# Two hybrid decoder layers on eight cores: the first unit's inputs loaded together, weight casts spread over the program, light units later, residual steps spaced out

## The chip, the cores and the metric

The kernel runs on the 8 cores of one Trainium2 chip. Each core works on half of one sequence of the batch and shares nothing with the others. The metric is the device time of one launch in microseconds (us), that of the slowest core. Engines are TensorE (PE; its weight loads are PEld), VectorE (DVE), ScalarE (ACT), GpSimd (POOL) and SyncE (SP). Transfers are issued by SP (queue q1, "hardware_dynamic") and by POOL (queue q0, "software_dynamic"), and all of them run on the core's 16 DMA engines.

## What is computed

Two layers, each of this form (x is 4 x 2048 x 2048 in float32; the input projection has 6016 columns, cut into 13 groups here):

```python
h = rms_norm(x, pre_w)
za, zb, zc, zd, gate = jnp.split(h @ w_in, SPLITS, axis=-1)
ya = rwkv7_mixer(token_shift(za, mu), ...)      # delta-rule state, carried along the sequence
yb = swa_sink_attention(zb, sinks)              # window 128, grouped queries, ALiBi
yc = pool_mixer(zc, pool_w, pool_scale)
yd = spatial_gating(zd, sgu_norm_w, sgu_w, sgu_b)
y = jnp.concatenate([ya, yb, yc, yd], axis=-1) * jax.nn.silu(gate)
return x + rms_norm(y @ w_out, post_w)
```

## The kernel before

**Units.** The sequence is cut into blocks of 512 tokens. A unit is (layer, block, full): `UNITS` (line 24) lists eight of them, and unit n means its n-th entry. A full unit does everything; a light unit (full = 0) only carries the recurrent state of layer 1 through a block whose output this core does not need, and unit `LAST_LIGHT` also computes the few columns that the next block looks back at. Dense matmuls are issued in chunks: a chunk is 16 accumulating matmuls (128 output columns by 512 tokens, or the reverse), and chunks come in weight groups (X, A0 to A3 with 3 chunks each; GA, GB, GC, Q, C, GD, VD, U with 4; the output projection O0 to O3 with 4). A full unit runs X, A0 to A3, then O0 to O3 of the full unit before it, then GA to U: 63 chunks, except unit 0, which has no O groups and 47 chunks. After the last unit come the O groups of unit 7.

**Order of work.** `schedule()` writes one list `SCHED` for all engines. Time in it is counted in slots, two for each chunk (h = 0 and h = 1), and every other piece of work is put at a slot: "na"/"nb"/"nt" (normalise one of four 128-token tiles of x and transpose it into `hT`, from 30 slots before the unit's first chunk, every 6 slots), "pp" to "rh" (RWKV), "as" to "ao" (attention), "fo" (residual) and so on. Each engine walks the list in order and waits on semaphores, so one late item holds everything behind it on its engine.

**Weights.** The weights lie in DRAM in float32. `cast` (line 1177) is a POOL DMA that copies one group from DRAM to DRAM (`wsc_in`, `wsc_out`) as bfloat16: 34 of them, 5 issued at the start (`pool_prog`, line 1187) and one at every third chunk after that (`CAST_AT`), in the order of `casts`. `w_load` (line 1328) is an SP DMA that brings a group from there to one of two buffers `wbuf`, issued when the group two before it has been used: 1.57 MB for a 3-chunk group, 2.10 MB for a 4-chunk group. Every unit loads all its groups again.

**x.** `x_load` (line 1353) brings one 128-token tile (1.05 MB) to the only buffer `xt`, and is issued when ScalarE has read the tile before it. `act_na` (line 741) squares and sums it, `act_nb` (line 753) scales it into `xn`.

**Residual.** `dve_fo` (line 1156) computes x + norm(y w_out) for half a token tile, eight steps (i, h) for a unit. `schedule()` puts them at `pos[u, "O3", i] + 1 + h`, next to the O3 chunks. The x values come to `xr` (two halves, 0.52 MB each) by `res_load` (line 1405), and `sp_fo` (line 1413) waits for a step, issues its store, and then the load of the step after it, which waits for the store of two steps before:

```python
        m = 2 * i + h + 1
        if 2 <= m < 8:
            res_load(q, u, m)
```

The output of the O chunks waits in the `hT` buffer of the next unit; `xr` shares its memory with `zc`, which the C chunks write.

Of the kernel before, what the change touches and what calls it, by code (L numbers as in the profile page):

```python
# [9 lines left out]
AF = mybir.ActivationFunctionType  # L10
# [3 lines left out]
D = 2048  # L14
# [6 lines left out]
L = 2  # L21


UNITS = [(0, 0, 1), (0, 1, 1), (1, 0, 0), (0, 2, 1), (1, 1, 0), (0, 3, 1), (1, 2, 1), (1, 3, 1)]
NU = len(UNITS)
LAST_LIGHT = 4


GIN = [("X", 3), ("A0", 3), ("A1", 3), ("A2", 3), ("A3", 3), ("GA", 4), ("GB", 4), ("GC", 4), ("Q", 4), ("C", 4),
# [32 lines left out]
CB = {}  # L62
# [121 lines left out]
WGS = []  # L184
# [23 lines left out]
def schedule():  # L208
    pos, base = {}, {}
    t = 0  # L210
    for k, (n, u, g, c) in enumerate(CHUNKS):
        base.setdefault(n, t)
        pos[u, g, c] = t + 1
        t += 2
    at = {}

    def put(s, *item):
        at.setdefault(max(int(s), -1), []).append(item)

    busy = 0  # L220
    for u, (l, b, full) in enumerate(UNITS):
        b0 = base[u]
        late = u > 0 and not UNITS[u - 1][2]
        n0, ns = (b0 - 22, 5) if late else (b0 - 30, 6)
        if u == 0:
            n0, ns = -1, 0
        for i in range(4):
            put(n0 + ns * i, "na", u, i)
            put(n0 + ns * i + 2 if u else -1, "nb", u, i)
            for h in range(2):  # L230
                put(n0 + ns * i + 4 + h if u else -1, "nt", u, i, h)
# [24 lines left out]
        for g in range(4):
            put(pos[u, "C", g] + 1, "pw", u, g)
            put(pos[u, "C", g] + 4, "pm", u, g)
        gs = max(rend + 2, pos[u, "C", 3] + 6)
        for p in range(4):  # L260
            for k in range(4):
                put(gs + 3 * p + k, "gn", u, p, k)
        for i in range(4):
            t = pos[u, "Q", 3] + 2 + 6 * i
            for cc in range(2):
                put(t + cc, "as", u, i, cc)
                put(t + 2 + cc, "av", u, i, cc)
            put(t + 5, "ao", u, i)
        put(pos[u, "Q", 3] + 2 + 18 + 6, "ac", u)
        for i in range(4):  # L270
            put(pos[u, "VD", i] + 1, "sv", u, i)
            put(pos[u, "VD", i] + 2, "sw", u, i)
        for g in range(4):
            put(pos[u, "U", g] + (0 if (u, g) == (NU - 1, 3) else 2), "sg", u, g)
        for i in range(4):
            for h in range(2):
                put(pos[u, "O3", i] + 1 + h, "fo", u, i, h)
    seq = list(at.pop(-1, []))
    for k, (n, u, g, c) in enumerate(CHUNKS):
# [31 lines left out]
def build():  # L311
# [6 lines left out]
    x_d = din("x", [SEQ, D])  # L318
# [16 lines left out]
    def sb(stk, name, shape, dt=F32):  # L335
        return stk.enter_context(nc.sbuf_tensor("sb_" + name, list(shape), dt))
# [90 lines left out]
    p_sg, v_sg, g_sg = sig("pe_sgu"), sig("dve_sgu"), sig("pool_sgu")  # L427
    v_out, g_out = sig("dve_out"), sig("pool_out")
    d_cst, d_small = sig("dma_const", 16), sig("dma_small", 16)
    d_x, d_sgub = sig("dma_x", 16), sig("dma_sgub", 16)  # L430
    d_w = [sig("dma_w%d" % i, 16) for i in range(2)]
    d_xr = [sig("dma_res%d" % i, 16) for i in range(2)]
    d_o = [sig("dma_out%d" % i, 16) for i in range(2)]
    d_pw = [sig("dma_postw%d" % i, 16) for i in range(2)]
    casts = [(0, g) for g, _ in GIN] + [(0, "O%d" % m) for m in range(4)]
    l1 = ["X", "A0", "A1", "A2", "A3", "C", "GA", "GB", "GC", "Q", "GD", "VD", "U"]
    casts += [(1, g) for g in l1 + ["O%d" % m for m in range(4)]]
    d_cast = {lg: sig("dma_cast%d%s" % lg, 16) for lg in casts}

    EMPTIED = {"nt": [v_nrm], "pp": [a_pre, v_pre], "rw": [v_rw], "ru": [a_rw], "rh": [v_rw, a_rw], "gn": [v_gn, a_gn],  # L440
# [66 lines left out]
    def pe_ck(q, e, it):  # L507
# [3 lines left out]
        if h == 0:  # L511
            q.wait_ge(a_ck, ("free", kk - 2))
            q.wait_ge(v_ck, ("free", kk - 2))
            j = WI[u, g]
            q.wait_ge(d_w[j % 2], j)
            if g[0] == "O":
                q.wait_ge(v_gn, ("y", u, 3))
                q.wait_ge(v_att, ("y", u, 3))
                q.wait_ge(v_pl, ("y", u, 3))
                q.wait_ge(v_sg, ("y", u, 3))  # L520
            else:
                q.wait_ge(v_nrm, (u, 3, 1))
# [217 lines left out]

    def act_na(q, e, it):
        _, u, i = it
        q.wait_ge(d_x, (u, i))
        t = NT.index((u, i))
        if t:
            q.wait_ge(p_nrm, NT[t - 1] + (1,))
        o0 = 4 * (t % 4)
        for h in range(2):
            sl = slice(h * 1024, (h + 1) * 1024)
            e.activation(out=xn[:, sl], in_=xt[:, sl], func=AF.Square, scale=D ** -0.5, accum_out=sm[:, o0 + h:o0 + h + 1])\  # L750
                .then_inc(*a_nrm.hit((u, i, "ss", h)))

    def act_nb(q, e, it):
        _, u, i = it
        t = NT.index((u, i))
        q.wait_ge(g_nrm, (u, i))
        q.wait_ge(a_nrm, (u, i, "ss", 1))
        for h in range(2):
            sl = slice(h * 1024, (h + 1) * 1024)
            e.activation(out=xn[:, sl], in_=xt[:, sl], func=AF.Identity, scale=sm[:, 4 * (t % 4) + 3:4 * (t % 4) + 4])\  # L760
                .then_inc(*a_nrm.hit((u, i, "xn", h)))

    def act_ck(q, e, it):
# [311 lines left out]
    def dve_as(q, e, it):  # L1075
        _, u, i, cc = it
        q.wait_ge(a_att, ("e", u, i, cc, 1))
        lo = CB["E"][0] + cc * 1024
        e.tensor_tensor(out=pexp[cc][:, :], in0=pexp[cc][:, :], in1=cb[:, lo:lo + 1024], op=ALU.mult).then_inc(*v_att.hit(("p", u, i, cc)))

    def dve_av(q, e, it):
# [97 lines left out]
        u = 0 if l == 0 else 6  # L1179
        q.e.dma_start(out=wsrc(u, g, 1)[0], in_=wsrc(u, g, 0)[0]).then_inc(*d_cast[l, g].hit("done"))  # L1180

    CAST_AT = {}
    for _n in range(len(casts)):
        if _n >= 5:
            CAST_AT[3 * (_n - 5)] = _n

    def pool_prog(q):
        e = q.e
        for n, (o_, i_) in enumerate(((wua, wua_d), (poolw, poolw_d), (wsT, wsT_d))):
            flat = o_[:].rearrange("p l n -> p (l n)") if n == 0 else o_[:].rearrange("p l g n -> p (l g n)")  # L1190
            e.dma_start(out=flat, in_=i_[:, :]).then_inc(*d_small.hit("all"))
        for n in range(5):
            cast(q, n)
        for i, tl in enumerate((Hf, Hb, carry, kx, va, hist)):
            e.memset(tl[:], 0.0).then_inc(*g_set.hit(i))
        e.memset(eb[:], 1.0).then_inc(*g_set.hit("eb"))
# [131 lines left out]
    def w_load(q, j):  # L1328
        if j >= len(WGS):
            return  # L1330
        u, g = WGS[j]
        if j > 1:
            q.wait_ge(p_ck, WGS[j - 2] + (LASTC[WGS[j - 2]],))
        q.wait_ge(d_cast[UNITS[u][0], g], "done")
        src, w = wsrc(u, g, 1)
        q.e.dma_start(out=wbuf[j % 2][:, 0:16 * w], in_=src).then_inc(*d_w[j % 2].hit(j))

    def sp_prog(q):
        e = q.e
        for nm, o_, i_ in (("cb", cb, cb_d), ("cf", cf, cf_d), ("pcol", pcol, pcol_d)):  # L1340
            e.dma_start(out=o_[:], in_=i_[:, :]).then_inc(*d_cst.hit(nm))
        e.dma_start(out=es[:, :], in_=sink_d[0:1, :].partition_broadcast(128)).then_inc(*d_cst.hit("sink"))
        for nm in ("cb", "cf", "pcol"):
            d_cst.mark(nm)
        for it in SCHED:
            SP_AT[it[0]](q, e, it)
        for k in range(2):
            q.wait_ge(d_o[k], ("o", FULLS[-1], 3, k))
# [157 lines left out]
```

## Time and profile before

| | before |
|---|---|
| time, median of 3 runs | 2832.4 us (2829.76 to 2833.37) |
| the profiled execution's own time | 2824.2 us |
| its span (first to last instruction, slowest core) | 2822.6 us |
| spans of the 8 cores | 2794.3 to 2822.6 us |
| busy: PE, DVE, ACT, POOL | 1963.8, 1175.4, 973.9, 412.2 us |
| DMA packets, bytes | 45184, 379.33 MB |

All rows below are of core 6, the slowest. Busy time is a mean over stages that have different limits, so the table alone does not say what bounds the kernel; the views by stage do. A cast is counted in the bytes it writes (2 bytes for each element), though it reads twice as many.

### The profile page before, as it was taken

The numbers are of one execution on the slowest core, as the hardware profiler recorded it, in microseconds if no ns is written. First come the engines' busy times: TensorE is split into PE (matmuls) and PEld (weight loads), VectorE is DVE, ScalarE is ACT, GpSimd is POOL, SyncE is SP. The second block draws the span as 40 slices with busy tenths as digits, with TensorE's granted clock in tenths as the row PEclk, the third lists the DMA queues.
The fourth block names the chain that finished last, engine by engine and source line by source line (L and its number), as shares of the span: only waits on it lengthen the run. The fifth ranks groups of instructions, "written<-read, shape, count | busy, mean of one in ns | idle before, by whom it ended". The sixth has DMA issues, their size and how long they took to land.

```text
span 2822.6 us, 55631 instructions; the slowest of 8 cores (2794.3 to 2822.6 us)
## 1 busy us (share of the span) xinstructions
PE 1963.8 (70%) x21868; PEld 992.8 (35%) x22208; DVE 1175.4 (42%) x1934; ACT 973.9 (35%) x1639; POOL 412.2 (15%) x681
## 2 busy tenths in 40 slices
PE   0246657655538777966886688499785978777883
PEld 0112324312224333432453344145343434344431
DVE  0124235423223455444564544357453444544342
ACT  0223224332112555225445522435441344422330
POOL 1011021220000221001211200221220022200210
PEclk9978879877769999989997799799897999998997
DMA  9799988997875343252323234432235332333324
GB/s 153 116 153 162 156 155 158 157 163 125 171 156 140 150 155 129 103 191 97 121 95 143 83 114 151 128 149 88 90 135 157 114 142 101 123 132 143 124 101 153
DMA packets 45184, 379.33 MB, mean 134 GB/s; under 512 B 5120, under 2 KB 5376, under 8 KB 22016
## 3 DMA queue, kind: packets, MB, share of 16 engines
q1 hardware_dynamic: 39600, 308.91, 33.0%
q0 software_dynamic: 5328, 66.85, 18.8%
q8 instruction: 181, 2.97, 0.4%
q14 instruction: 75, 0.61, 0.1%
HBM read 417.42 MB, written 91.23 MB: 180 GB/s over the span
## 4 chain that ended last, share of the span: by engine, by line
PE 41%; DMA 27%; DVE 10%; issue 10%; ACT 9%; POOL 2%; another core or an unknown queue 1%; SPq 1%; DVEq 0%; ACTq 0%; POOLq 0%
PE dense L544 21%; PE dense L539 8%; DMA sb_xr<-x 7%; DMA sb_wbuf<-wsc_in 6%; PE solve L564 6%; DMA sb_xt<-x 4%; DMA sb_pw<-post_norm_w 4%; DMA sb_xr<-x_scratch 2%; PE comm L564 2%; DMA wsc_in<-w_in_p 2%; DVE sb_xr L1169 2%; DVE sb_PR L1022 1%; PE dense L541 1%; ACT sb_xn L750 1%; ACT sb_xn L760 1%
## 5 line engine op out<-in xcount | busy, mean ns | idle before, releaser
L544 PE MATMUL dense<-sb_hT,sb_wbuf 128*128 128x512 bf16 (+2 forms) x4246 | 1058.0, 397 | 179.3 <-DMA sb_wbuf<-wsc_in 88.2
L544 PEld LDWEIGHTS dense<-sb_hT,sb_wbuf 128*128 128x128 bf16 x4464 | 421.4, 103 | 658.5 <-issue 280.1
L539 PE MATMUL dense<-sb_wbuf,sb_yT 128*128 128x512 bf16 x1447 | 368.0, 403 | 59.9 <-ACT sb_aob L827 21.5
L539 PEld LDWEIGHTS dense<-sb_wbuf,sb_yT 128*128 128x128 bf16 x1536 | 144.6, 102 | 219.9 <-issue 82.1
L827 ACT ACTIVATE sb_aob<-dense 128x512 bf16<-128x512 f32 x96 | 57.2, 596 | 406.5 <-DVE sb_hT L984 406.5
L1022 DVE TENSOR_TENSOR sb_PR<-solve,sb_cb 128x512 bf16<-128x512 f32 x256 | 163.5, 681 | 35.3 <-PE solve L564 34.6
L1033 DVE TENSOR_TENSOR sb_TT<-solve,sb_TT 128x512 bf16<-128x512 f32 x160 | 110.0, 687 | 156.6 <-PE solve L564 156.5
L1266 POOL TENSOR_TENSOR sb_Hf<-sb_hs,sb_sC 128x256 f32<-128x256 f32 x64 | 43.4, 677 | 809.6 <-DVE sb_hs L1047 809.6
L1169 DVE SCALAR_TENSOR_TENSOR sb_xr<-sb_hT,sb_sm,sb_xr 128x1024 f32<-128x1024 bf16 x48 | 61.6, 1283 | 239.1 <-DMA sb_xr<-x 172.8
L504 PE MATMUL comm<-sb_cb,sb_xn 128*128 128x128 bf16 x512 | 49.4, 254 | 160.2 <-ACT sb_xn L760 131.1
L564 PE MATMUL solve<-sb_PR 64*64 64x64 bf16 x4608 | 106.6, 197 | 56.5 <-DVE sb_TT L1025 39.3
L984 DVE TENSOR_TENSOR sb_hT<-dense,sb_pw 128x512 bf16<-128x512 f32 x96 | 66.1, 689 | 186.3 <-PE dense L539 119.3
L974 DVE SCALAR_TENSOR_TENSOR sb_rk<-dense,sb_pcol,sb_shb 128x512 f32<-128x512 f32 x56 | 42.0, 750 | 235.7 <-ACT sb_shb L796 233.7
L978 DVE SCALAR_TENSOR_TENSOR sb_yT<-sb_shb,dense 128x512 bf16<-128x512 f32 x96 | 65.9, 687 | 175.4 <-ACT sb_shb L798 175.1
L871 ACT CAST sb_PR<-solve 128x512 bf16<-128x512 f32 x128 | 74.8, 584 | 165.6 <-PE solve L564 165.4
L564 PEld LDWEIGHTS solve<-sb_PR 64*64 64x64 bf16 x4608 | 92.4, 113 | 72.3 <-issue 72.1
L796 ACT ACTIVATE sb_shb<-dense,sb_pcol 128x512 f32<-128x512 f32 x96 | 64.9, 683 | 151.1 <-PE dense L544 149.8
L798 ACT ACTIVATE sb_shb<-dense 128x512 f32<-128x512 f32 x96 | 56.5, 596 | 164.0 <-PE dense L544 163.8
L564 PE MATMUL comm<-sb_PR 64*64 64x64 bf16 x1408 | 72.2, 200 | 57.0 <-DVE sb_Hb L1052 44.1
L750 ACT ACTIVATE sb_xn<-sb_xt 128x1024 bf16<-128x1024 f32 x64 | 67.0, 1052 | 129.5 <-DMA sb_xt<-x 122.1
L872 ACT CAST sb_PR<-solve 128x512 bf16<-128x512 f32 x160 | 94.7, 592 | 24.1 <-PE solve L564 23.9
L541 PE MATMUL dense<-sb_wbuf,sb_hT 128*128 128x512 bf16 x358 | 98.5, 418 | 5.4 <-issue 4.4
(168 smaller groups left out, 2970.8 us busy)
## 6 DMA issues: line engine op xcount, KB each, us to landing
sb_wbuf<-wsc_in SPq DMA_DIRECT2D x49, 2048.0 KB, 8.1
sb_wbuf<-wsc_in SPq DMA_DIRECT2D x40, 1536.0 KB, 6.7
sb_wbuf<-wsc_out SPq DMA_DIRECT2D x24, 2048.0 KB, 7.9
wsc_in<-w_in_p POOLq DMA_DIRECT2D x16, 2048.0 KB, 33.1
sb_xt<-x SPq DMA_DIRECT2D x16, 1024.0 KB, 6.0
wsc_out<-w_out_p POOLq DMA_DIRECT2D x8, 2048.0 KB, 36.6
sb_xr<-x SPq DMA_DIRECT2D x32, 512.0 KB, 7.1
x_scratch<-sb_xr SPq DMA_DIRECT2D x32, 512.0 KB, 3.6
```

Source lines behind the costliest of these rows:

```text
L539: mm = e.matmul(P[:, :], lhsT=yT[:, k, c * 128:(c + 1) * 128], rhs=wt[:, k, :], start=s_, stop=t_)
L541: mm = e.matmul(P[:, :], lhsT=hh[:, k, c * 128:(c + 1) * 128], rhs=wt[:, k, :], start=s_, stop=t_)
L544: mm = e.matmul(P[:, 0:m], lhsT=wt[:, k, c * 128:(c + 1) * 128], rhs=hh[:, k, 512 - m:512], start=s_, stop=t_)
L564: mm = e.matmul(P[h_, cols], lhsT=lf(h_), rhs=rf(h_), start=start, stop=stop, skip_group_check=True)
L750: e.activation(out=xn[:, sl], in_=xt[:, sl], func=AF.Square, scale=D ** -0.5, accum_out=sm[:, o0 + h:o0 + h + 1])\
L871: e.copy(out=PR[:, :, 0:64], in_=tiles(SB[1][:, :], 8)).then_inc(*a_rw.hit(("LT", u, d, st)))
L872: e.copy(out=PR[:, :, 384:448], in_=tiles(SB[2][:, :], 8)).then_inc(*a_rw.hit(("L", u, d, st)))
L978: e.scalar_tensor_tensor(out=yT[:, GATES[g] + c, :], in0=ringbuf(u, g, c)[:, 0:512], scalar=1.0, in1=P[:, :], op0=ALU.add, op1=ALU.mult)\
L984: e.tensor_tensor(out=obuf(n)[:, c, m * 512:(m + 1) * 512], in0=P[:, :], in1=pw[:, m % 2, :], op=ALU.mult).then_inc(*v_ck.hit(key))
L1022: e.tensor_tensor(out=PR[:, (j // 2) * 4 + p, :], in0=SB[m % 3][:, :], in1=C_("mask"), op=ALU.mult).then_inc(*v_rw.hit(("rp", u, d, m)))
L1033: e.tensor_tensor(out=TT[:, :, :], in0=tiles(SB[0][:, :], 8), in1=TT[:, :, :], op=ALU.add).then_inc(*v_rw.hit(("TT", u, d, st)))
L1169: e.scalar_tensor_tensor(out=xr[:, h, :], in0=obuf(n)[:, i, h * 1024:(h + 1) * 1024], scalar=sm[:, 59:60], in1=xr[:, h, :], op0=ALU.mult, ...
```

## The change

The units become (0,0), (0,1), (0,2), light (1,0), (0,3), light (1,1), (1,2), (1,3): each light unit stands one full unit later, and `LAST_LIGHT` is 5. The residual steps of a unit are put every three slots from the last O3 chunk on. Unit 0's four tiles of x are loaded at once: into `xt`, into a new tile `xs1` in memory not yet used, and into the two halves of `rk`. The first two weight groups are read by POOL as a casting DMA straight into `wbuf`, from where SP stores them to `wsc_in` for later units. Only one other cast (A1 of layer 0) is issued at the start; the other 31 are put at chosen chunks: 12 in unit 0, 6 in unit 1, 7 in unit 2, 6 in unit 4. The ALiBi part of the constants is loaded after that with a semaphore of its own.

```diff
-UNITS = [(0, 0, 1), (0, 1, 1), (1, 0, 0), (0, 2, 1), (1, 1, 0), (0, 3, 1), (1, 2, 1), (1, 3, 1)]
+UNITS = [(0, 0, 1), (0, 1, 1), (0, 2, 1), (1, 0, 0), (0, 3, 1), (1, 1, 0), (1, 2, 1), (1, 3, 1)]
-LAST_LIGHT = 4
+LAST_LIGHT = 5
...
-                put(pos[u, "O3", i] + 1 + h, "fo", u, i, h)
+                put(pos[u, "O3", 3] + 1 + 3 * (2 * i + h), "fo", u, i, h)
...
+    def xtile(u, i):
+        if u or i == 0:
+            return xt[:, :]
+        return xs1[:, :] if i == 1 else rk[:, 4 * i - 8:4 * i - 4, :].rearrange("p a t -> p (a t)")
...
-            q.wait_ge(d_w[j % 2], j)
+            q.wait_ge(d_w[j % 2] if j > 1 else d_wf[j], j)
...
-        q.wait_ge(d_x, (u, i))
+        q.wait_ge(d_x if u else d_x0[i], (u, i))
...
+        q.wait_ge(d_alibi, "E")
...
-    CAST_AT = {}
-    for _n in range(len(casts)):
-        if _n >= 5:
-            CAST_AT[3 * (_n - 5)] = _n
+    CAST_IN = [(0, g) for g in ("X", "A0", "A1", "A2", "A3", "GA", "GB", "GC", "Q", "C", "GD", "VD")] + [(1, "X"), (1, "A1")]
+    CAST_IN += [(0, "O1"), (1, "GB"), (1, "C"), (1, "U"), (2, "A0"), (2, "A2"), (1, "O1"), (1, "O3"), (2, "GB"), (2, "C"), (2, "U")]
+    CAST_IN += [(4, "X"), (4, "A2"), (2, "O0"), (2, "O2"), (4, "GA"), (4, "GC")]
+    assert len(CAST_IN) == len(casts) - 3
+    CAST_AT = {CKI[ug + (min(c for u, g, c in CKI if (u, g) == ug),)]: n + 3 for n, ug in enumerate(CAST_IN)}
...
-        for n in range(5):
-            cast(q, n)
+        for j in range(2):
+            e.dma_start(out=wbuf[j][:, 0:16 * 384], in_=wsrc(0, WGS[j][1], 0)[0]).then_inc(*d_wf[j].hit(j))
+        cast(q, 2)
...
-        if j > 1:
-            q.wait_ge(p_ck, WGS[j - 2] + (LASTC[WGS[j - 2]],))
+        q.wait_ge(p_ck, WGS[j - 2] + (LASTC[WGS[j - 2]],))
+        q.wait_ge(d_cast[UNITS[WGS[j - 2][0]][0], WGS[j - 2][1]], "done")
...
+        for i in range(4):
+            e.dma_start(out=xtile(0, i), in_=x_d[i * 128:(i + 1) * 128, :]).then_inc(*d_x0[i].hit((0, i)))
+        for j in range(2):
+            q.wait_ge(d_wf[j], j)
+            e.dma_start(out=wsrc(0, WGS[j][1], 1)[0], in_=wbuf[j][:, 0:16 * 384]).then_inc(*d_cast[0, WGS[j][1]].hit("done"))
+        e.dma_start(out=cb[:, lo:lo + 2048], in_=cb_d[:, lo:lo + 2048]).then_inc(*d_alibi.hit("E"))
...
-        if i == 0:
+        if i == 0 and u:
             x_load(q, u, i)
-            if u == 0:
-                w_load(q, 0)
-                w_load(q, 1)
...
-        if i < 3:
+        if i < 3 and u:
             x_load(q, u, i + 1)
```

## Rows read from the trace of the kernel before

**Rows 1.** The page, part 2: the span in 40 slices of 70.6 us.

```profile
PEclk9978879877769999989997799799897999998997
DMA  9799988997875343252323234432235332333324
```

**Rows 2.** The page, part 3: DMA queue, packets, MB, share of 16 engines.

```profile
q1 hardware_dynamic: 39600, 308.91, 33.0%
q0 software_dynamic: 5328, 66.85, 18.8%
```

**Rows 3.** Busy time in nine windows: unit 0 to unit 7, the last O groups.

```profile
127.00:511.00 384.00, 247.60 (x2784) 125.50 (x2828) 137.83 (x233) 117.58 (x189) 59.07 (x101) 0.84 0.94 155
511.00:1028.00 517.00, 318.82 (x3041) 154.61 (x3090) 181.18 (x291) 154.19 (x255) 72.31 (x109) 0.82 0.73 152
1028.00:1089.00 61.00, 45.52 (x206) 20.12 (x208) 25.98 (x33) 34.61 (x49) 10.69 (x26) 0.86 0.40 149
1089.00:1472.00 383.00, 306.00 (x4067) 160.40 (x4131) 190.13 (x332) 151.38 (x261) 56.21 (x95) 0.95 0.34 123
1472.00:1598.00 126.00, 74.38 (x899) 41.87 (x907) 67.43 (x89) 68.93 (x111) 26.24 (x43) 0.73 0.32 116
1598.00:1981.00 383.00, 316.16 (x4459) 167.06 (x4526) 191.45 (x330) 146.14 (x258) 52.09 (x93) 0.94 0.36 124
1981.00:2372.00 391.00, 304.05 (x3164) 150.48 (x3206) 184.78 (x304) 149.55 (x251) 64.50 (x97) 0.90 0.33 118
2372.00:2723.00 351.00, 286.30 (x2952) 141.14 (x2996) 162.01 (x263) 121.54 (x209) 57.41 (x87) 0.92 0.35 127
2723.00:2823.00 100.00, 56.84 (x251) 25.39 (x256) 22.47 (x36) 11.00 (x32) 2.19 (x4) 0.80 0.45 145
```

The columns are: window and length, then busy time (and instructions) of PE, PEld, DVE, ACT, POOL, then the granted clock, the DMA share and GB/s.

**Rows 4.** DMA queues, 200 to 250 us (packets, MB, share).

```profile
q0 software_dynamic: 287, 4.18, 69.2%
q1 hardware_dynamic: 280, 3.88, 30.9%
```

**Rows 5.** DMA queues, 90 to 95 us: a cast beside an x tile.

```profile
q0 software_dynamic: 39, 0.48, 85.6%
q1 hardware_dynamic: 36, 0.22, 18.9%
```

**Rows 6.** Timeline of ACT and PE, 0 to 140 us.

```profile
20.29 1.06 ACT L750 ACTIVATE sb_xn<-sb_xt 128x1024 bf16<-128x1024 f32 x1 [5.98 <-DMA sb_xt<-x]
...
96.86 1.06 ACT L750 ACTIVATE sb_xn<-sb_xt 128x1024 bf16<-128x1024 f32 x1 [71.01 <-DMA sb_xt<-x]
...
118.70 1.06 ACT L750 ACTIVATE sb_xn<-sb_xt 128x1024 bf16<-128x1024 f32 x1 [5.12 <-DMA sb_xt<-x]
...
127.34 8.11 PE L544 MATMUL dense<-sb_hT,sb_wbuf 128*128 128x512 bf16 x31 [1.95 <-DVE sb_hT L947]
```

**Rows 7.** Waits of DVE at line 1169 in five windows, units 1, 3, 5, 6, 7.

```profile
DVE sb_xr L1169 <- DMA sb_xr<-x: 68.1, 7, 19.8
DVE sb_xr L1169 <- DMA sb_xr<-x: 33.5, 7, 6.6
DVE sb_xr L1169 <- DMA sb_xr<-x: 33.7, 7, 5.9
DVE sb_xr L1169 <- DMA sb_xr<-x: 37.4, 7, 7.5
DVE sb_xr L1169 <- DMA sb_xr<-x_scratch: 29.6, 6, 6.3
```

**Rows 8.** Timeline, unit 3: its last residual step (DVE), its first VD chunk (ACT).

```profile
1274.74 1.28 DVE L1169 SCALAR_TENSOR_TENSOR sb_xr<-sb_hT,sb_sm,sb_xr 128x1024 f32<-128x1024 bf16 x1 [4.02 <-DMA sb_xr<-x]
...
1424.86 0.60 ACT L818 ACTIVATE sb_vg<-dense 128x512 bf16<-128x512 f32 x1
```

**Rows 9.** Timeline of DVE, the end: O3's first chunk, the first residual step.

```profile
2769.88 0.69 DVE L984 TENSOR_TENSOR sb_hT<-dense,sb_pw 128x512 bf16<-128x512 f32 x1 [2.76 <-PE dense L539]
...
2772.92 1.29 DVE L1169 SCALAR_TENSOR_TENSOR sb_xr<-sb_hT,sb_sm,sb_xr 128x1024 f32<-128x1024 bf16 x1 [0.86 <-POOL sb_sm L1321]
```

More of the change, by code:

```diff
@@ L396, in build @@
     with contextlib.ExitStack() as st:
+        xs1 = sb(st, "xs1", [128, D])
+    with contextlib.ExitStack() as st:
         yc = sb(st, "yc", [128, 512])
@@ L429, in build @@
     d_cst, d_small = sig("dma_const", 16), sig("dma_small", 16)
+    d_x0 = [sig("dma_x_first%d" % i, 16) for i in range(4)]
+    d_alibi = sig("dma_alibi", 16)
     d_x, d_sgub = sig("dma_x", 16), sig("dma_sgub", 16)
     d_w = [sig("dma_w%d" % i, 16) for i in range(2)]
+    d_wf = [sig("dma_w_first%d" % i, 16) for i in range(2)]
     d_xr = [sig("dma_res%d" % i, 16) for i in range(2)]
@@ L435, in build @@
     casts = [(0, g) for g, _ in GIN] + [(0, "O%d" % m) for m in range(4)]
-    l1 = ["X", "A0", "A1", "A2", "A3", "C", "GA", "GB", "GC", "Q", "GD", "VD", "U"]
-    casts += [(1, g) for g in l1 + ["O%d" % m for m in range(4)]]
+    casts += [(1, g) for g in ("X", "A0", "A1", "A2", "A3", "C", "GA", "GB", "GC", "Q", "GD", "VD", "U", "O0", "O1", "O2", "O3")]
     d_cast = {lg: sig("dma_cast%d%s" % lg, 16) for lg in casts}
@@ L473, in ring_prev @@
         return RINGC[r] if r >= 0 else None
-    def vtok(c_):
-        return va[:, c_[0], c_[1]:c_[2], :, 0:64]
+    def xtile(u, i):
+        if u or i == 0:
+            return xt[:, :]
+        return xs1[:, :] if i == 1 else rk[:, 4 * i - 8:4 * i - 4, :].rearrange("p a t -> p (a t)")
     def tiles(ap, n):
@@ L749, in act_na @@
             sl = slice(h * 1024, (h + 1) * 1024)
-            e.activation(out=xn[:, sl], in_=xt[:, sl], func=AF.Square, scale=D ** -0.5, accum_out=sm[:, o0 + h:o0 + h + 1])\
+            e.activation(out=xn[:, sl], in_=xtile(u, i)[:, sl], func=AF.Square, scale=D ** -0.5, accum_out=sm[:, o0 + h:o0 + h + 1])\
                 .then_inc(*a_nrm.hit((u, i, "ss", h)))
@@ L759, in act_nb @@
             sl = slice(h * 1024, (h + 1) * 1024)
-            e.activation(out=xn[:, sl], in_=xt[:, sl], func=AF.Identity, scale=sm[:, 4 * (t % 4) + 3:4 * (t % 4) + 4])\
+            e.activation(out=xn[:, sl], in_=xtile(u, i)[:, sl], func=AF.Identity, scale=sm[:, 4 * (t % 4) + 3:4 * (t % 4) + 4])\
                 .then_inc(*a_nrm.hit((u, i, "xn", h)))
@@ L1339, in sp_prog @@
         e = q.e
-        for nm, o_, i_ in (("cb", cb, cb_d), ("cf", cf, cf_d), ("pcol", pcol, pcol_d)):
-            e.dma_start(out=o_[:], in_=i_[:, :]).then_inc(*d_cst.hit(nm))
+        lo = CB["E"][0]
+        for nm, o_, i_ in (("cf", cf[:], cf_d[:, :]), ("pcol", pcol[:], pcol_d[:, :]), ("cb", cb[:, 0:lo], cb_d[:, 0:lo])):
+            e.dma_start(out=o_, in_=i_).then_inc(*d_cst.hit(nm))
         e.dma_start(out=es[:, :], in_=sink_d[0:1, :].partition_broadcast(128)).then_inc(*d_cst.hit("sink"))
```

## The prediction

> **What bounds the kernel now.** I read the page's slices first. The DMA engines are 70 to over 90% busy in the first twelve slices, 850 us, and 20 to 50% in nearly all that follow; the granted clock of TensorE falls to 0.6 and 0.7 in four slices of that first part, where the engine is idle most [rows 1]. So there are two regimes: a first part that transfers bound, and a second that they don't. The queue table says who fills them: q0, the casts, takes 18.8% of 16 engines' span (531 us) for 66.85 MB; q1 takes 33.0% (931 us) for 308.91 MB [rows 2]. A megabyte written by a cast thus costs 7.9 us of all engines, one of q1 3.0 us.
>
> Then the stages. Unit 0 takes 384 us, unit 1 517, the light units 61 and 126, the other full units 383, 383, 391 and 351, and the last O groups 100 [rows 3]. Unit 0 has 47 chunks and unit 3 has 63, and yet they take the same time: unit 0 and unit 1 are what is wrong. In front of them stand 127 us in which the dense chunks haven't begun [rows 6]: ScalarE got the first tile of x at 20.3 us and the second only at 96.9, because x shares the engines with five casts. With both queues loaded, 50 us move 4.18 MB on q0 and 3.88 MB on q1 [rows 4]: 84 and 78 GB/s, against 332 GB/s for q1 alone (308.91 MB in 931 us, [rows 2]). So a 2.10 MB weight load takes 27 us beside casts and 6.3 alone.
>
> Last, the residual steps: VectorE stands still in front of them for 33.5, 33.7, 37.4 and 29.6 us in units 3, 5, 6 and 7, and 68.1 in unit 1 [rows 7]; with it the banks of the dense chunks aren't emptied, so TensorE stands too.
>
> **The change part by part.** The sum is made on the span, 2822.6 us.
>
> *Start.* Up front there are now three casts, not five, and four x tiles behind one another on q1. In 5 us beside a cast q1 passes 36 packets and q0 39 [rows 5], so a packet pair on each of the 16 engines takes 5 x 16 / 37 = 2.2 us; a tile of x is 128 packets of 8 KB, 8 on each engine, 17 us. Tile 0 came at 20.3 and now has 0.5 MB less of constants ahead: about 17. Tiles 1 to 3 follow at 17 us each: 68. From the norm of the last tile to the first dense chunk it is 127.34 - 118.70 = 8.6 us [rows 6]. First chunk at about 75 instead of 127: **-52**. If x didn't suffer from the casts, ScalarE's own pace (a tile in about 7 us) would set it at 50; if the small transfers held it, 100. The group X lies in `wbuf` by then, since its cast is the first.
>
> *Unit 0.* The new schedule issues each cast about three groups ahead, so q0 is rarely empty. From the first chunk on q0 must carry A2, A3 (1.57 MB each), eight groups of 2.10 and O0, O1: 24.1 MB, 287 us at 84 GB/s. In that time q1 moves 22.4 MB of its 32.4 (loads A1 to U 21.5, the next unit's X and A0 3.1, x 4.2, the two new stores 3.1, the constants' rest 0.5); the other 10 MB take 30 us alone. 317 us; O1's tail isn't needed for unit 1's first chunk, and some waits of single transfers come on top: 305. Unit 1 then starts at 75 + 305 = 380 instead of 511. The floor is compute: 353.6 us for 126 slots (391 - 37.4 in unit 6, [rows 3, 7]), 2.81 a slot, so 264 for 94 slots. The ceiling is 384 as now. 305 - 384 = **-79**. The tiles of x for unit 1 and the loads stand in one queue behind each other, as they do now.
>
> *Price of a cast later.* Nineteen casts are left for units 1, 2 and 4. Today's unit 1 shows what they cost where they are always queued: 517 us, less unit 6's 353.6, less its residual wait of 68.1, is 95 us with some 15 casts in it (13 issued there and two still queued), 6.3 each; with the excess of the residual wait over the usual 34 it is 8.6. Spread out, part is hidden by slack: a group's chunks take 8 slots, 22 us, against a load of 27 beside a cast and some 8 without. I take 5 us each, bounds 0 and 8.6.
>
> *Residual spacing.* Between unit 3's last residual step, at slot 63, and its first VD chunk, at slot 111, 48 slots take 149 us [rows 8], 3.1 each, so three slots give 9.3 us a step. A step's own chain (load, 1.28 us of VectorE, store issue) took 7 to 8 us when nothing stood between (33.5 us waited over seven steps, about 5 each, [rows 7], plus the step and its issue). So outside casts the wait goes nearly to nothing, and in its place the load is hidden behind the GA to GC chunks. The last step comes at slot 83, before C's at 95, which needs the memory of `xr`, and before the next unit's norm at 96, which needs `hT`. Where a cast runs in this stretch a step's load is slow again; that is in the 5 us a cast.
>
> *Stages, new against old* (full unit after a full one 353.6; after a light one 383 - 33.6 = 349.5, rows 3 and 7):
> - unit 1: 353.6 + 6 x 5 = 384, was 517: **-133**
> - unit 2, (0,2), now after a full unit: 353.6 + 7 x 5 = 389, was 383: **+6**
> - unit 4: 349.5 + 6 x 5 = 380, was 383: **-3**
> - unit 6, now after a light unit: 349.5, was 391: **-42**
> - unit 7: 351 - 29.6, **-30**
> - light units: same chunks and the same neighbours in kind, 0.
>
> *The end.* The last unit's residual steps have no chunks behind them to be spaced over; they now all come after the last O3 chunk instead of after its second. Chunks come every 3.45 us there (2.76 waited + 0.69), so the last is at 2769.9 + 3 x 3.45 = 2780.2 and the first step 3 us later, at 2783.3 instead of 2772.9 [rows 9]. Its seven followers keep their chain: **+10**.
>
> *New waits.* `w_load` also waits for the store of the group that was in the buffer; it matters for A1 and A2 alone. SP issues the stores before the list and waits for each casting load; what stands behind it is the ALiBi constants, first needed in the attention of unit 0, and A1's load, which waits for A1's cast at about 65 us anyway. Nothing: 0, at most one load beside a cast, 19 us.
>
> Sum: -52 - 79 - 133 + 6 - 3 - 42 - 30 + 10 = -323, span 2500. The profiled execution was 2824.2, 1.6 above its span, and the median of the runs 8.2 above that: **2509 us**.
>
> The Trainium skill ("DMA: Bandwidth & Descriptors", section "Anatomy of one DMA — SWDGE (gpsimd) path") fits a DMA from GpSimd as 2.0 us plus its bytes over 436 GB/s, by which a group of 4.2 MB read would be cast in 11.6 us. The trace disagrees: q0 writes 2.10 MB in 25 us in rows 4. By the fit the casts would not bind anything, which is the first rival.
>
> **The rivals.**
> - *Transfers stop binding.* With casts only as needed, DMA falls below saturation and everything hides: start at 50, unit 0 at 264, casts later free. 2500 - (380 - 314) - 95 = 2339. For it: later units run with DMA at a third. Against: in unit 0 the bytes alone need 317 us.
> - *Casts cost as much as now.* Unit 0 stays at 384 and each later cast costs 8.6: 2500 + 79 + 68 = 2647. For it: every group of unit 0 still needs its own cast first. Against: 21 casts were issued before unit 1 began, now 15.
> - *The residual waits stay.* If a step's load, now on its own among weight loads, is still waited for, the four gains of 30 to 37 us and one of 34 in unit 1 fall away: 2500 + 168 = 2668. Against: 9.3 us a step against 7 to 8.
> - *The later casts stall their units outright* (the one that ends slower). Every load and x tile beside a cast is waited for in full: ScalarE waits for each x tile, TensorE for each group. It decides from 95 + 323 = 418 us over 19 casts, 22 us each; at the 27 us of a load beside a cast it is 2500 - 95 + 513 = 2918. Against: unit 1 today paid at most 8.6.
> - *It doesn't do what it says*, as when tiles of x still come one by one: only the start is at stake, and the time stays below 2560.
>
> **How the numbers follow.** Forecast, within 60 us of its sum: 0.64. Transfers stop binding, wholly or half: 0.12. Casts cost as now: 0.12. Residual waits stay: 0.07. Start not gained: 0.03. Later casts stall outright: 0.02. The range takes in the forecast with its bounds (casts at 0 to 8.6, -95 and +68; start 50 to 100), half of the first rival and part of the second: 2405 to 2615. A measurement of this kernel can tell about 0.2% from no change; on this side of it all cases but the last lie: faster 0.97, same 0.01, slower 0.02.
>
> **What would show it.** Right: first dense chunk near 75 us with x tiles some 17 us apart; unit 1 starting near 380; DMA slices below 9 after slice 6 but above 5 through unit 4; waits of VectorE at the residual step under 10 us in a unit without casts and more in units 2 and 4; the first of the last eight steps about 10 us behind its old place. Wrong: a first chunk at 50 or 100; unit 0 near 264 or 384; units 1, 2 and 4 near 350 or above 410; residual waits still near 34 in units 6 and 7.

## The result and the profile after

| | before | after |
|---|---|---|
| time, median of 5 runs | 2833.4 us | 2649.3 us |
| ratio | | 0.9357, 95% interval 0.934 to 0.9373 |
| span of the slowest core | 2822.6 (core 6) | 2647.5 (core 3) |
| mean span of the 8 cores | 2810 | 2621 |

The forecast was 2509 us with a range of 2405 to 2615. The change is faster, by 184 us and not by 324.

The ratio, here and below, is of executions at the usual clock; a few ran slower with the cores of one die at a lower clock; those are left out, and the run without unit 0's casts, whose profile is one of them, is read from cores 4 to 7 alone.

The stages of the slowest core after, as windows of busy time (columns as under [rows 3]), are unit 0, 1, 2, light, 4, light, 6, 7, the last O groups:

```profile
59.00:447.00 388.00, 252.99 (x2828) 124.56 (x2828) 140.20 (x235) 118.57 (x190) 56.90 (x97) 0.84 0.82 144
447.00:825.00 378.00, 300.44 (x3061) 145.10 (x3062) 175.99 (x282) 146.37 (x243) 64.03 (x97) 0.92 0.54 151
825.00:1244.00 419.00, 310.22 (x3099) 149.10 (x3098) 174.88 (x288) 145.48 (x244) 64.46 (x103) 0.89 0.63 158
1244.00:1308.00 64.00, 44.48 (x208) 19.11 (x207) 25.98 (x33) 34.53 (x49) 10.90 (x27) 0.89 0.48 145
1308.00:1703.00 395.00, 317.92 (x4130) 161.15 (x4129) 189.59 (x324) 151.56 (x261) 59.52 (x99) 0.92 0.55 149
1703.00:1832.00 129.00, 77.34 (x912) 42.46 (x910) 68.17 (x90) 68.91 (x111) 27.05 (x45) 0.75 0.31 115
1832.00:2194.00 362.00, 325.85 (x4530) 168.36 (x4529) 192.93 (x338) 146.45 (x258) 52.09 (x93) 0.95 0.37 132
2194.00:2540.00 346.00, 295.15 (x3132) 141.91 (x3130) 173.35 (x284) 132.49 (x227) 62.48 (x93) 0.95 0.35 123
2540.00:2648.00 108.00, 58.07 (x256) 25.58 (x256) 25.13 (x39) 11.01 (x32) 2.68 (x5) 0.78 0.40 143
```

Beside [rows 3]: the program starts 68 us earlier, unit 1 is shorter by 139, unit 6 by 29, and unit 0, which was to lose 79, takes 388 us and not 384. The slices answer to [rows 1]:

```profile
PEclk9688888998989898988998989987998999899996
DMA  9989875545636677635565763232335422236233
```

The DMA engines are at least 70% busy in the first six slices (66 us each), not in the first twelve. Slices 7 to 24, to which the later casts are now spread, read 3 to 7. The forecast had named slices above 5 through unit 4 as a sign of being right, and several of them read 3 to 5.

The start, timeline of ScalarE and TensorE on core 3, answers to [rows 6] (`xs` and `rk` hold tiles 1 to 3 of x):

```profile
26.74 1.06 ACT L757 ACTIVATE sb_xn<-sb_xs 128x1024 bf16<-128x1024 f32 x1 [1.25 <-PE comm L511]
...
36.06 1.06 ACT L757 ACTIVATE sb_xn<-sb_rk 128x1024 bf16<-128x1024 f32 x1 [3.79 <-DMA sb_rk<-x]
...
51.33 1.06 ACT L757 ACTIVATE sb_xn<-sb_rk 128x1024 bf16<-128x1024 f32 x1 [9.73 <-DMA sb_rk<-x]
...
59.59 8.94 PE L551 MATMUL dense<-sb_hT,sb_wbuf 128*128 128x512 bf16 x32 [1.57 <-DVE sb_hT L954]
...
124.54 3.57 PE L551 MATMUL dense<-sb_hT,sb_wbuf 128*128 128x512 bf16 x8 [42.08 <-DMA sb_wbuf<-wsc_in]
```

Tile 1 was there before it was asked for, tiles 2 and 3 came 15 us apart, and the first chunk began at 59.6 us. But then, after X and A0, TensorE stood 42 us for the third group.

A stage's length differs between cores by up to 23 us (unit (0,2) after: 396 to 419), so the experiments are compared by the mean over the 8 cores. A unit's start is the copy of its first chunk to `sb_lora` on ScalarE, the last stage's start the issue of the last pair of `pw` loads; "first" is that copy in unit 0. All in us, light units left out (62 to 66 and 125 to 129); units named by (layer, block). The run without unit 0's casts has no row.

| run | first | (0,0) | (0,1) | (0,2) | (0,3) | (1,2) | (1,3) | last O | mean span |
|---|---|---|---|---|---|---|---|---|---|
| before | 135 | 374 | 516 | 387 | 380 | 387 | 339 | 102 | 2810 |
| after | 69 | 374 | 379 | 405 | 393 | 361 | 340 | 110 | 2621 |
| e1 residual steps back | 69 | 373 | 387 | 414 | 416 | 382 | 360 | 103 | 2695 |
| e2 no later casts | 72 | 369 | 353 | 352 | 364 | 360 | 340 | 111 | 2512 |
| e3 unit 0 without loads | 69 | 297 | 380 | 407 | 396 | 361 | 339 | 111 | 2550 |
| e4 cast again, not stored | 68 | 377 | 376 | 398 | 392 | 363 | 343 | 111 | 2620 |
| e5 quarter casts | 64 | 353 | 385 | 399 | 381 | 361 | 342 | 108 | 2584 |
| e6 first x tile early | 70 | 365 | 365 | 388 | 396 | 361 | 339 | 109 | 2584 |
| e7 casts one place earlier | 70 | 378 | 371 | 400 | 386 | 361 | 342 | 111 | 2609 |
| e8 old order of units | 70 | 376 | 385 | 388 | 394 | 364 | 321 | 112 | 2599 |
| e10 together | 64 | 345 | 389 | 385 | 383 | 363 | 321 | 102 | 2540 |
| e11 before, spacing alone | 136 | 380 | 508 | 365 | 361 | 366 | 321 | 113 | 2740 |

### The profile page after: what moved, and what is told of

Its sections match the earlier page's. It is cut to its first block, busy times and chain, and to the rows that moved or that the text cites. A ratio compares the mean times of both kernels' runs of the same rounds, so it can differ in the third digit from the quotient of the medians.

```text
span 2647.5 us, 55953 instructions; the slowest of 8 cores (2599.2 to 2647.5 us)
## 1 busy us (share of the span) xinstructions
PE 1990.5 (75%) x22208; PEld 983.5 (37%) x22208; DVE 1177.9 (44%) x1934; ACT 974.4 (37%) x1639; POOL 410.7 (16%) x681
## 4 chain that ended last, share of the span: by engine, by line
PE 44%; DMA 20%; ACT 11%; issue 10%; DVE 10%; POOL 2%; another core or an unknown queue 2%; SPq 1%; DVEq 0%; ACTq 0%; POOLq 0%
PE dense L551 20%; PE dense L546 12%; PE solve L571 6%; DMA sb_xr<-x 5%; DMA sb_xt<-x 5%; DMA sb_wbuf<-wsc_in 4%; PE comm L571 2%; DMA sb_xr<-x_scratch 2%; DMA sb_rk<-x 2%; DMA sb_xt<-x_scratch 1%; DVE sb_xr L1177 1%; PE dense L548 1%; ACT sb_xn L757 1%; DMA sb_pw<-post_norm_w 1%
## 5 line engine op out<-in xcount | busy, mean ns | idle before, releaser
L551 PE MATMUL dense<-sb_hT,sb_wbuf 128*128 128x512 bf16 (+1 forms) x4464 | 1103.0, 397 | 162.6 <-DMA sb_wbuf<-wsc_in 78.9
L546 PE MATMUL dense<-sb_wbuf,sb_yT 128*128 128x512 bf16 x1536 | 374.6, 393 | 4.5 <-DVE sb_yT L1162 4.0
L571 PE MATMUL solve<-sb_TT,sb_PR 64*64 64x64 bf16 x2560 | 71.8, 196 | 34.8 <-ACT sb_PR L879 17.1
L571 PEld LDWEIGHTS solve<-sb_TT,sb_PR 64*64 64x64 bf16 x2560 | 54.8, 110 | 107.1 <-issue 107.1
```

The source lines that it names most:

```text
L546: mm = e.matmul(P[:, :], lhsT=yT[:, k, c * 128:(c + 1) * 128], rhs=wt[:, k, :], start=s_, stop=t_)
L551: mm = e.matmul(P[:, 0:m], lhsT=wt[:, k, c * 128:(c + 1) * 128], rhs=hh[:, k, 512 - m:512], start=s_, stop=t_)
L571: mm = e.matmul(P[h_, cols], lhsT=lf(h_), rhs=rf(h_), start=start, stop=stop, skip_group_check=True)
```

## The experiments

**Residual spacing taken back.**

```diff
-                put(pos[u, "O3", 3] + 1 + 3 * (2 * i + h), "fo", u, i, h)
+                put(pos[u, "O3", i] + 1 + h, "fo", u, i, h)
```

> Undoes the residual spacing alone (each step back beside its own O3 chunk). If the spacing gave what the forecast said (34 us in each of units 1, 2, 4 and 6, 30 in unit 7, minus 10 at the end), the time rises by some 150 us to about 2800, and units 6 and 7 grow by 34 and 30. If another wait took its place in most units, as unit 7 suggests (346 us after, 351 before), it rises by 40 to 80 us only.

The ratio to the kernel before is 0.9565 (0.9543 to 0.9587) against 0.9357: some 59 us. By stage the spacing gives 8, 9, 23, 21 and 20 us and takes 7 at the end. In unit (1,2) the waits of VectorE are, with the steps back and then spaced (groups of the waits: sum, count, longest), first with the steps back:

```profile
DVE sb_xr L1177 <- DMA sb_xr<-x: 29.9, 7, 6.5
...
DVE sb_hT L991 <- PE dense L546: 17.8, 11, 3.3
```

and spaced, in the changed kernel:

```profile
DVE sb_hT L991 <- PE dense L546: 25.3, 14, 3.3
...
DVE sb_xr L1177 <- DMA sb_xr<-x: 5.5, 2, 3.4
```

These two units are on different cores (4 and 3); the table's means say the same. 24 us of the wait go, the unit is 21 shorter, and VectorE waits 7.5 more for the O chunks. The wait was not worth its full length: the rival of 40 to 80 us holds.

**The spacing alone, in the kernel before** (the same edit the other way):

```diff
-                put(pos[u, "O3", i] + 1 + h, "fo", u, i, h)
+                put(pos[u, "O3", 3] + 1 + 3 * (2 * i + h), "fo", u, i, h)
```

> The kernel before with the residual spacing alone. From the run that took the spacing back (+63 us in the time; 8, 9, 23, 21 and 20 us a unit, 7 given back at the end): the time falls by 60 to 80 us. By the forecast's full 34 a unit: by 150. If transfers that are always queued behind casts swallow it in unit 1, by 50.

0.9716 (0.9681 to 0.9752), 80 us. Units (0,2), (0,3), (1,2), (1,3) lose 22, 19, 21 and 18 us, unit (0,1) under its queued casts 8; unit (0,0) takes 6 more and the last O stage 11 more.

**No later casts.**

```diff
+        if scr:
+            l = 0
...
-            if k in CAST_AT:
+            if k in CAST_AT and CAST_AT[k] < 15:
```

> Leaves out the 19 casts after O1 of layer 0; later groups read what was cast for layer 0 (layer 1 and O2, O3 are so computed with other weights, the work is the same). Forecast's price of 5 us a cast: -95 us. Priced by units 1, 2 and 4 of the run after against 354, 354 and 350: -134. If casts beside later units are hidden (rival): within 20 us. Units 1 and 2 should come to 354 if casts are all that they pay.

This kernel leaves out 19 casts, so its result is not that of the two layers; the ratio is 0.8923 (0.8898 to 0.8947). Units (0,1), (0,2) and (0,3) fall by 26, 53 and 29 us: 108 for 19 casts, 5.7 each. Without casts they take 353, 352 and 364, where the forecast had bases of 353.6, 353.6 and 349.5. The forecast's price and two of its bases hold; the unit after a light one was 14 too low.

**Unit 0 without weight loads.**

```diff
         u, g = WGS[j]
+        if u == 0:
+            return
```

> Unit 0 loads no weight group after the first two and computes on what lies in the buffers; all casts, stores and x tiles stay. If weight loads bind unit 0 (theory), it falls from 387 us to 264 to 300 and the time by 90 to 120 us. If its own chains of engine waits or the tiles of x for unit 1 bind it (rival), it stays above 350 and the time falls by less than 40.

Unit 0 takes 297 us instead of 374, and the ratio is 0.908 (0.9037 to 0.9124). Unit 0 computes on the first two groups' values throughout.

With casts alone the unit is still 33 us above its length with loads alone (264, the next run), though TensorE waits for no weights. Two terms add up to about that. TensorE's own busy time is 245 us at a granted clock of 0.92, against 233 at 0.96 there. And its waits put down to "issue", for which the profile shows no releaser, are 25 us against 1.

**Unit 0 without casts.**

```diff
-            if k in CAST_AT:
+            if k in CAST_AT and CAST_AT[k] > 14:
...
-        cast(q, 2)
```

> Unit 0's twelve casts and A1's are left out; all groups of layer 0 except X, A0, O2 and O3 read the first columns that were stored (so those products use other weights). Loads, stores and x tiles of unit 0 stay, and so do the 19 later casts. Theory: only the two kinds of transfer together bind unit 0 (without its loads it takes 297 us); then it takes 270 to 300 us here, A1's wait of 42 us goes, and the time falls by 75 to 105 us. Rival: q1's own 30 MB with their order (stores, constants, x tiles in front of loads) bind it; then it stays above 340.

The ratio is 0.893 (0.8896 to 0.8964). Unit 0 takes 264 us (mean of cores 4 to 7), against 371 on the same cores after. That is the compute floor of 264 that the forecast worked out of slots. Either kind of transfer alone leaves the unit at 264 to 297; the two together make 374. In that run TensorE doesn't wait for weights in unit 0 at all; its first such wait is in unit 1 (timeline of TensorE, core 5), and unit 0's window is this:

```profile
338.33 3.57 PE L554 MATMUL dense<-sb_hT,sb_wbuf 128*128 128x512 bf16 x8 [4.41 <-DMA sb_wbuf<-wsc_in]
...
58.00:325.00 267.00, 232.94 (x2818) 118.36 (x2817) 139.72 (x235) 118.37 (x190) 50.98 (x86) 0.96 0.33 109
```

In the changed kernel the waits for weights were 63.3 us on core 3 (TensorE's waits in unit 0):

```profile
PE dense L551 <- DMA sb_wbuf<-wsc_in: 63.3, 4, 42.1
...
PE solve L571 <- DVE sb_TT L1032: 23.5, 2, 22.6
```

and ScalarE's in the same stretch:

```profile
ACT sb_xn L757 <- DMA sb_xt<-x: 23.9, 3, 20.7
```

The 22.6 us of the solve is ScalarE's 20.7 for a tile of x, handed on: ScalarE stands in the list before the RWKV work, and TensorE after it.

With that the unit's length on core 3, 383 us from first chunk to first chunk, is accounted for: 264 us, 63 for weights, some 23 for tiles of x, 20 of TensorE's own busy time (253 at a clock of 0.84, against 233 at 0.96), and 17 of "issue" waits, 387 in all.

**The first two groups cast again instead of stored.**

```diff
-            e.dma_start(out=wsrc(0, WGS[j][1], 1)[0], in_=wbuf[j][:, 0:16 * 384])...
+            if k in (CKI[0, "GD", 2], CKI[0, "VD", 2]):
+                cast(q, 0 if k == CKI[0, "GD", 2] else 1)
```

> Groups X and A0 are not stored from the buffers; they are cast again from DRAM to DRAM at unit 0's GD and VD chunks, so that only the ALiBi constants stand ahead of A1's load on q1. If the two stores (3.1 MB at some 75 GB/s, 42 us) are what A1's load waits for, its wait falls from 42 us to about 5, and the time by 15 to 35 us, since q0 must carry 3.1 MB more later. If the load is bound by q1's share whatever stands ahead, or A1's cast is what is late, the time stays within 10 us.

0.9326 (0.9296 to 0.9357), within 10 us. A1's wait falls, and the groups behind it wait in its place (timeline of TensorE, core 2):

```profile
97.46 3.57 PE L551 MATMUL dense<-sb_hT,sb_wbuf 128*128 128x512 bf16 x8 [17.79 <-DMA sb_wbuf<-wsc_in]
...
120.69 3.57 PE L551 MATMUL dense<-sb_hT,sb_wbuf 128*128 128x512 bf16 x8 [9.73 <-DMA sb_wbuf<-wsc_in]
...
166.12 3.57 PE L551 MATMUL dense<-sb_hT,sb_wbuf 128*128 128x512 bf16 x8 [11.58 <-DMA sb_wbuf<-wsc_in]
```

The stores were what A1's load waited for, and taking them away doesn't shorten the unit: the two casts moved to its end fall on the tiles of x, for which ScalarE waited 45.4 us here (its waits in unit 0, core 2) and 23.9 in the changed kernel (core 3):

```profile
ACT sb_xn L757 <- DMA sb_xt<-x: 45.4, 3, 20.6
```

In the mean of the 8 cores, TensorE's waits for weights fall from 62 to 50 us and ScalarE's for x grow from 20 to 41.

**Casts one place earlier.**

```diff
-... n + 3 for n, ug in enumerate(CAST_IN)}
+... n + 4 for n, ug in enumerate(CAST_IN[:-1])}
...
+        cast(q, 3)
```

> Every cast one place earlier in the list, two of them up front. Theory: unit 0's 317 us of transfer work take 388 because the casts are issued by the progress of the chunks and q0 runs dry while the chunks wait (DMA share 0.41 at 125 to 150 us, 0.37 at 325 to 350). Then the lead fills the first gap, unit 0's DMA share rises over 0.85 and it falls by 15 to 35 us. Rival: with q0 never dry q1 has only 78 GB/s, as in the kernel before, whose unit 0 took 374 too; then unit 0 stays within 10 us of 374 or grows.

0.9327 (0.9244 to 0.9409); unit 0 takes 378 us, and its DMA share is 0.85 where it was 0.82 (mean of the cores). That q0 runs dry is not what lengthens the unit: with the lead the waits for weights in unit 0 grow, from 63.3 to 73.6 us, the longest from 42.1 to 47.6 (TensorE's waits, unit 0):

```profile
PE dense L551 <- DMA sb_wbuf<-wsc_in: 73.6, 4, 47.6
```

**Casts in quarters.**

```diff
+        for s_ in range(4):
+            q.e.dma_start(out=o_[:, s_ * w:(s_ + 1) * w], in_=i_[:, s_ * w:(s_ + 1) * w])...
```

> Each cast is issued as four DMAs of a quarter of the columns, so its packets are 3 or 4 KB and not 12 or 16; bytes and order are the same. If the queues take turns packet by packet (theory), q1 gets several times its share beside a cast: unit 0's waits for weight groups (63 us) fall below 25, the x tiles' and residual steps' waits too, and units 1, 2 and 4 lose most of their price against the run without later casts (26, 53 and 29 us); the time falls by 50 to 120 us. If turns are by bytes, or the casts themselves then come too late (rival), unit 0 stays at 374 or grows and the time is within 30 us.

0.9206 (0.9172 to 0.924), 43 us less than after. Unit 0 falls to 353, unit (0,3) by 12, (0,2) by 6, (0,1) grows by 6. The gain is below the theory's 50 to 120 us and above the rival's 30.

What a load gets beside a cast is read from stretches in which both are under way all the time (packets, MB, share), first of the changed kernel, core 3, 278 to 294 us:

```profile
q0 software_dynamic: 82, 1.15, 61.1%
q1 hardware_dynamic: 80, 1.31, 30.3%
```

and then with quarters, core 0, 141 to 157 us, one whole load of a weight group:

```profile
q0 software_dynamic: 268, 0.99, 53.4%
q1 hardware_dynamic: 139, 2.10, 48.1%
```

With whole casts q1 moves about as many bytes as q0, as in [rows 4]; with quarters it moves twice as many, 2.10 MB in 16 us (131 GB/s), where at the 78 GB/s of [rows 4] a load takes 27. That is less than the four times of one packet for one packet: two packets of a cast go by for each of q1's. So turns packet by packet, as packets are counted here, are ruled out. A fixed stretch hides most of the shift: from 200 to 250 us q1 moves 3.15 MB with whole casts and 3.85 with quarters, and from 31 to 124 us 7.02 and 8.69, because with quarters its loads are done sooner and it then has nothing to move (no load is under way for about a third of those 50 us).

**First tile of x six slots early.**

```diff
+        if u:
+            put(n0 - 6, "xl", u)
```

> The first x tile of each unit is loaded 6 slots ahead of its norm instead of at the same slot. In the run after, ScalarE waited 20.7 us at that place in unit 0, 13.9 in unit 1, 19.8 in unit 2, about 5 elsewhere. If these are real stalls of all engines: -50 to -75 us over the program. If other waits take their place, as with the residual steps where 33 us of wait gave 20: -30 to -45.

0.9221 (0.916 to 0.9283). Mean span -37: units (0,0), (0,1), (0,2) lose 9, 14 and 17 us, the later ones nothing. So it pays in the three units at whose end ScalarE had waited 14 to 21 us for the tile. Waits of some 5 us elsewhere gave nothing.

**The old order of units.**

```diff
-UNITS = [(0, 0, 1), (0, 1, 1), (0, 2, 1), (1, 0, 0), (0, 3, 1), (1, 1, 0), (1, 2, 1), (1, 3, 1)]
+UNITS = [(0, 0, 1), (0, 1, 1), (1, 0, 0), (0, 2, 1), (1, 1, 0), (0, 3, 1), (1, 2, 1), (1, 3, 1)]
```

> The units in their old order, everything else of the change kept (two casts moved a little to be in time). The schedule puts the RWKV work of a full unit that follows a light one up to slot 133 of its 126, so it runs over into the next unit. If that costs the next unit 20 us (unit 7 is 340 here, where the forecast had 321), unit 7 falls to 320 and the unit before it grows by some 15, and unit (0,2), after a light unit with the same casts, grows by 10; the total stays within 15 us. If the late light units are what saves time in the first stages, the total rises by 30 us or more.

0.9269 (0.9224 to 0.9314): faster than the change's order, mean span -22. Unit (1,3) takes 321 instead of 340, (0,2) 388 instead of 405; (1,2) doesn't grow (364, 361). Part of the 17 us in (0,2) is no gain: to be in time, one cast was moved from that unit into (0,1), which grows by 6. The late light units are a part of the change that costs. Unit (1,3) of the changed kernel holds 284 instructions of VectorE and 227 of ScalarE (its window above) where it held 263 and 209 before [rows 3]: work of the unit ahead of it runs over into it when a light unit stands just before (1,2). It is RWKV work: GpSimd writes the recurrent state `Hf` ten times in (1,3) of the changed kernel and eight times in the old order, on core 3 of both:

```profile
L1277 POOL TENSOR_TENSOR sb_Hf<-sb_hs,sb_sC x10: 619/620/622, 2201.4 to 2451.7; 128x256 f32<-128x256 f32 x10
...
L1277 POOL TENSOR_TENSOR sb_Hf<-sb_hs,sb_sC x8: 619/620/622, 2291.1 to 2409.7; 128x256 f32<-128x256 f32 x8
```

**Together**: quarter casts, early x tile, old order (each as above), and the last unit's steps back beside their chunks.

```diff
+                put(pos[u, "O3", i] + 1 + h if u == NU - 1 else pos[u, "O3", 3] + 1 + 3 * (2 * i + h), "fo", u, i, h)
```

> Quarter casts, first x tile 6 slots early, the old order of units, and the last unit's residual steps back beside their O3 chunks. Alone the first three gave 37, 37 and 22 us (mean over the cores' spans), the last should give 8. If they don't share their gains: 2621 - 104 = 2517 mean span and a time near 2545. If the first two remove the same waits of the x tiles: 2540 mean and 2565.

0.9004 (0.8965 to 0.9043), a median of 2556.7 us, 3.8% below the change; no kernel that does all the work was clearly faster. The mean span is 2540, so quarters and early tile share part of their gain. Its unit 0 on core 1:

```profile
60.00:410.00 350.00, 256.29 (x2837) 127.32 (x2836) 141.94 (x237) 120.85 (x195) 75.25 (x134) 0.86 0.97 161
```

The DMA share is 0.97 where it was 0.82: hardly a gap is left in the transfers, so what remains to be gained in unit 0 is the time that they take.

**Together with the lead, and with eighths** (two kernels; the lead is the edit above, the eighths are this).

```diff
-        for s_ in range(4):
+        for s_ in range(8):
```

> The run with everything together, and every cast one place earlier as in the run with the lead. There the lead gave nothing, because beside 12 and 16 KB cast packets A1's load waited 47.6 us with q1 short of bytes. If q1's small share was what made the lead useless, it now helps: unit 0 falls from 345 to 325 to 335. If the gaps of unit 0 are waits for single loads whatever q0 holds, it stays within 6 us of 345.

> The run with everything together, with casts in eighths (packets of 1.5 and 2 KB). If q1's share goes on rising as cast packets shrink: unit 0 falls below 335 and the first full units after it by 5 us each. If small packets cost engine time of their own (at quarters q0's share of 16 engines was 19.7% of a 2% shorter span, as much as whole), or POOL's eight issues of 0.55 us get in its way, it grows.

0.9014 (0.8989 to 0.904) and 0.9009 (0.8975 to 0.9043), unit 0 at 350 and 343 us: neither moves it. It is not that q1 gets no more. With eighths, on core 2 from 142 to 156 us, it moves a group in 14 us beside a cast (150 GB/s), 2.6 times the bytes of q0:

```profile
q0 software_dynamic: 447, 0.81, 52.6%
q1 hardware_dynamic: 144, 2.10, 50.3%
```

But the engines are full: their share in unit 0 is 1.00 in both kernels, and the casts take more of their time. That time is the share of q0 by the length of the unit, here 380, 345 and 342 us. First the kernel before with its whole casts (core 6, 127 to 507 us), then quarters (together, core 1, 55 to 400), then eighths (core 2, 54 to 396):

```profile
q0 software_dynamic: 2232, 30.67, 65.6%
...
q0 software_dynamic: 7440, 25.72, 65.1%
...
q0 software_dynamic: 15196, 26.21, 69.9%
```

That is 8.1, 8.7 and 9.1 us of all engines for a megabyte written; the means over the 8 cores are 8.0, 8.7 and 9.2. Whole casts cost 8.0 in the changed kernel too, where the share is 0.82 and not 0.94. So quarters cost more by their packets, and not by how full the engines are. Of the step to eighths a part is fullness: quarters with the lead, whose share is also 1.00, cost 8.9.

## Why the prediction was wrong

**Start, -52: right in kind, 15 us too careful.** The first chunk came at 59.6, not 75. Tiles 2 and 3 came 15 us apart (17 forecast), but tile 1 was not waited for. Why it came so early was not tested.

**Unit 0, -79: the step that failed.** It lost nothing. The amount of work was nearly right: a share of 0.82 of 388 us is 318 us of DMA, and the sum was 317. But the forecast then took 305 us for the stage, all of that work but a tail, as if the engines would never pause. The transfers are issued by the list as chunks go by, and each chunk waits for its own load, so a wait of the chunks is also a pause of the transfers. The two runs that leave out one kind put the unit at 297 and 264; together they cost 77 us (374 - 297) and 107 (371 - 264) more, and on core 3 the waits stand in three places: 42 us for A1, 21 for three later groups, some 23 for tiles of x. Behind them stand two terms that the sum didn't have: the lower clock and the "issue" waits, 20 and 17 us. "New waits: nothing, at most 19" is part of this step: A1's load stood behind two stores and the ALiBi constants. Yet neither that wait nor the lead of the casts was the cause by itself, since mending either moved the waits elsewhere and left the unit at 377 and 378. Nor are fuller engines enough: in these two runs their share was 0.89 and 0.85 and in the kernel before 0.94, each time with more megabytes of casts in the unit (28.0, 27.0 and 30.6, against 25.0 after). What did shorten it was q1's speed beside casts and an earlier x tile, to 345. There the engines are 97% busy, and about the same bytes fill 0.97 x 350 = 340 us of them where they filled 318. In the means over the cores the casts fill 222 us and not 201. Some 16 us of that are their smaller packets (25.7 MB at 8.65 us and not 8.04), the rest is 0.7 MB more of casts.

**Unit 1, -133: right.** 379 against 384 (mean before 516, -137). The price of a later cast, 5 us, measured 5.7; unit (0,2) paid 53 us for its seven, more than the 35 given.

**Residual spacing: right mechanism, over-sized.** Each full unit was credited with its whole wait, 30 to 37 us, and got 20 to 23 in the last three and 8 or 9 in units 1 and 2. On units 6 and 7 that is some 25 us of the miss. The 29.6 us of unit 7 in [rows 7] are those of a window that ends before its last step; the whole unit has 32.1 in seven waits, which would have made the forecast 2.5 us lower still.

**Order of units, taken at nothing beyond the swap of neighbours: wrong by some 20 us.** The forecast took unit 7's 351 for a stage of its own; it was short because of where the light units stood, which the change moved.

**The end, +10: right** (+7 to +8 in the means; the last O stage from 102 to 110).

**The rivals.** "Transfers stop binding" fell: 374 against 264. "Casts cost as much as now" was right for unit 0 and wrong for the later ones, 5.7 and not 8.6. "The residual waits stay" was about half right: by the run that takes the spacing back it is worth 81 us in the five units, where the forecast had 168. The late stall fell: it needed 22 us a cast. That the second rival's sum, 2647, stands 2 us from the measured 2649 is luck: its later casts are too dear, and it has neither the smaller gain of the spacing nor the cost of the order of units.

**The miss by stage**, each stage's change of mean length (table above) less the one forecast: start -66 against -52, -14; unit 0, 0 against -79, +79; unit 1, -137 against -133, -4; unit 2, +18 against +6, +12; unit 4, +13 against -3, +16; unit 6, -26 against -42, +16; unit 7, +1 against -30, +31; the end, +8 against +10, -2. Together 134 us, of a forecast of -323 and a measured mean of -189. The slowest core moved by 175 (2822.6 to 2647.5), some 14 less than the mean. The other way, the forecast put the time 10 us above the span, and it was 2 above.

**A misreading.** The clock of [rows 1] falls to 0.6 and 0.7 in six of the first twelve slices, not four, and not where TensorE is idlest: that is in the first two slices, mostly ahead of the first chunk, and they read 0.9. No term of the sum hangs on it.

## What to carry to other kernels

A sum of transfer work is not the length of a stage whose transfers are issued by its own progress: here 318 us of it took 388. Run the stage once without each kind of transfer before believing the sum. A wait on an engine that works through a list in order can be worth less than its length (here some 20 of 33 us), and a part of a change that is thought neutral, here an order of units, deserves its own run. Where two queues share engines, a first load placed a few slots earlier was a cheap cure: 37 us here, all of it where the load had been waited for 14 to 21 us. And bytes in a fixed stretch of time don't say what a queue gets, since a faster queue also runs out of work sooner: take a stretch in which both have work throughout.

## What the runs showed of the hardware that was not expected

The size of the packets of a cast sets what the other queue gets beside it, and what the cast costs. With 12 to 16 KB, 4 KB and 2 KB written per packet, q1 moved 1.1, 2.1 and 2.6 times the bytes of q0 while both had work (82, 131 and 150 GB/s), and a megabyte of a cast took 8.0, 8.7 and 9.2 us of the engines. The Trainium skill says that each DMA engine goes round its queues packet by packet ("DMA: Bandwidth & Descriptors", section "Queues, rings and completion order"). By that rule, with the packets as the profile counts them, q1 should have had about four times its share beside quarters; the trace shows not quite twice, with 268 packets of q0 to 139 of q1, so those packets are not the unit of the turns. With whole casts, 82 to 80, the same rows would have agreed with it. What the unit is, no run here tells.
